# GpSimd's order of work in an expert loop: the scatter's index column after the next gather instead of before it

### What does this kernel compute?

```python
def expert_dispatch(u, eid, gates, w_g, w_u, w_d):
    ...
    def run_block(args):
        tok, e = args
        xb = u_pad[tok]                                  # gather of the block's tokens
        hid = jax.nn.silu(xb @ w_g[e]) * (xb @ w_u[e])
        return hid @ w_d[e]
    yb = lax.map(run_block, (row_tok.reshape(nblk, MOE_BLK), blk_e)).reshape(rows, d)
    yb = yb * row_gate[:, None].astype(yb.dtype)
    return jnp.zeros((n + 1, d), yb.dtype).at[row_tok].add(yb)[:n]   # sums per token
```

### What was edited?

In the loop GpSimd's order was gather (block i+3), scatter (block i), copy of `ix_y` for block i+1. So the copy of `ix_y`, with its wait for the scatter's landing, stood ahead of the gather of the next turn. Now the loop's order is gather (i+4), copy of `ix_y` (i+1), scatter (i+1), with one gather and one scatter taken out ahead of the loop and one copy behind it. The table's entry for the loop's length is one smaller, since GpSimd's loop runs one turn less; the other engines add one to it and run as before.

```diff
-        then(dve.tensor_scalar(row[:, 3:4], block_end[:, EXP - 1:EXP], -2.0, None, ALU.add))
+        then(dve.tensor_scalar(row[:, 3:4], block_end[:, EXP - 1:EXP], -3.0, None, ALU.add))
...
+    def blocks_less_3(eng):
+        return eng.value_load(table[0:1, 3:4], min_val=EXP - 3, max_val=MOSTBLK - 3)
+
     def blocks_less_2(eng):
-        return eng.value_load(table[0:1, 3:4], min_val=EXP - 2, max_val=MOSTBLK - 2)
+        return blocks_less_3(eng) + 1
...
         gather(2)
-        most = blocks_less_2(pool)
-        with pool.Fori(0, most - 1) as i:
-            gather(i + 3)
-            add_to_h2(i)
+        gather(3)
+        add_to_h2(0)
+        less_3 = blocks_less_3(pool)
+        most = less_3 + 1
+        with pool.Fori(0, less_3 - 1) as i:
+            gather(i + 4)
             list_y(i + 1)
+            add_to_h2(i + 1)
+        list_y(less_3)
         copy_list(most, ix_a, tail_listed)
         copy_list(most + 1, ix_b, tail_listed)
-        add_to_h2(most - 1)
+        add_to_h2(less_3)
```

### What does the profiler show before the change?

How to read it: one execution, slowest core, us unless ns; L and a number is a source line. 1 busy time by engine, 2 the same in 40 slices (tenths; PEclk the granted TensorE clock), 3 DMA queues, 4 the chain that set the end, 5 groups by cost and what they waited for, 6 DMA issues and landing times.

```text
span 1256.5 us, 22056 instructions
## 1 busy us (share of the span) xinstructions
PE 1189.9 (95%) x5982; PEld 1001.3 (80%) x5982; DVE 913.8 (73%) x1187; ACT 852.1 (68%) x1041; POOL 278.6 (22%) x262
## 2 busy tenths in 40 slices
PE   3999999988999999997999999999999999999994
PEld 3998888876888888886788888888887888788773
DVE  5645666547677777757988857565887888888886
ACT  6428898646665666645877856565777777777775
POOL 2130000111012111003233431322234233334240
PEclk9999999998999999998999999999999999999997
DMA  5441101235233343246899988778999999999998
GB/s 199 147 146 42 41 17 52 51 108 156 74 90 90 117 128 93 91 176 197 346 390 391 406 294 286 266 257 318 373 386 379 357 387 387 376 369 389 367 333 333
DMA packets 67394, 295.48 MB, mean 235 GB/s; under 512 B 12181, under 2 KB 22806, under 8 KB 42770
## 3 DMA queue, kind: packets, MB, share of 16 engines
q1 hardware_dynamic: 48338, 252.63, 51.7%
q0 software_dynamic: 19008, 42.31, 13.9%
HBM read 263.98 MB, written 38.14 MB: 240 GB/s over the span
## 4 chain that ended last, share of the span: by engine, by line
PE 58%; DMA 24%; issue 6%; DVE 4%; POOL 3%; ACT 2%; POOLq 2%; DVEq 0%; SPq 0%; ACTq 0%
DMA h_dram<-y_sb,ix_y 19%; PE ps L693 16%; PE ps L2230 11%; PE ps L1318 8%; PE ps L2278 6%; PE ps L1270 4%; PE ps L713 3%; DMA ex<-u_dram,ix_x 2%; PE ps L1235 2%; POOL ix_x L2136 2%; PE ps L1246 2%; POOLq L2062 2%; PE ps L1296 1%; PE ps L2217 1%; DMA z_a<-h_dram,ix_a 1%
## 5 line engine op out<-in xcount | busy, mean ns | idle before, releaser
L2435 DVE TENSOR_TENSOR d_lo<-raw_w_down,d_hi 128x2048 fp32r<-128x2048 f32 x62 | 139.4, 2289 | 49.1 <-ACT d_hi L2328 49.1
L2435 DVE TENSOR_TENSOR g_lo<-raw_w_gate,g_hi 128x2048 fp32r<-128x2048 f32 x64 | 144.1, 2289 | 23.2 <-ACT g_hi L2328 23.1
L2435 DVE TENSOR_TENSOR u_lo<-raw_w_up,u_hi 128x2048 fp32r<-128x2048 f32 x64 | 144.3, 2289 | 15.5 <-ACT u_hi L2328 15.3
L2328 ACT ACTIVATE g_hi<-raw_w_gate 128x2048 fp32r<-128x2048 f32 x64 | 119.9, 1912 | 11.0 <-issue 6.9
L2328 ACT ACTIVATE u_hi<-raw_w_up 128x2048 fp32r<-128x2048 f32 x64 | 119.5, 1908 | 8.4 <-DMA raw_w_up<-in_w_up 8.3
L693 PE MATMUL ps<-h_hi,w_hi 128*128 128x432 f32 x336 | 122.9, 366 | 0.3 <-DVE h_lo L561 0.3
L693 PE MATMUL ps<-h_lo,w_hi 128*128 128x432 f32 x336 | 120.3, 358 | 0.0
L693 PE MATMUL ps<-h_hi,w_lo 128*128 128x432 f32 x336 | 120.0, 357 | 0.0
L2328 ACT ACTIVATE d_hi<-raw_w_down 128x2048 fp32r<-128x2048 f32 x62 | 115.6, 1907 | 1.1 <-DMA raw_w_down<-in_w_down 1.1
L2278 PE MATMUL ps<-d_hi,hid_hi 128*128 128x512 f32 x272 | 111.1, 408 | 0.3 <-DVE hid_lo L2464 0.3
L2278 PE MATMUL ps<-d_lo,hid_hi 128*128 128x512 f32 x272 | 107.5, 395 | 0.0
(11 more groups left out here) (344 smaller groups left out, 2719.1 us busy)
## 6 DMA issues: line engine op xcount, KB each, us to landing
raw_w_gate<-in_w_gate SPq DMA_DIRECT2D x64, 1024.0 KB, 9.6
raw_w_up<-in_w_up SPq DMA_DIRECT2D x64, 1024.0 KB, 9.1
raw_w_down<-in_w_down SPq DMA_DIRECT2D x62, 1024.0 KB, 10.6
k_win<-k_dram POOLq DMA_DIRECT2D x20, 384.0 KB, 4.6
w_raw<-in_w_in SPq DMA_DIRECT2D x14, 512.0 KB, 3.7
xh<-in_x SPq DMA_DIRECT2D x10, 512.0 KB, 3.3
h_dram<-xh SPq DMA_DIRECT2D x10, 512.0 KB, 4.8
u_dram<-u SPq DMA_DIRECT2D x10, 512.0 KB, 5.9
```

The lines of the kernel that those rows point to most:

```text
L2328: act.activation(hi[c][:, :], raw[c][:, :], ACT.Copy).then_inc(hi_done, 1)
L2435: dve.tensor_tensor(lo[c][:, :], raw[c][:, :], hi[c][:, :].bitcast(F32), ALU.subtract).then_inc(lo_done, 1)
```

### What were the times without the change?

| what | value |
|---|---|
| median of 3 runs | 1265.56 us (1254.9 to 1268.62) |
| the profiled execution's own time | 1258.19 us |
| its span | 1256.5 us |
| granted TensorE clock, mean | 0.987 |
| busy: TensorE, VectorE, ScalarE, GpSimd | 1189.9, 913.8, 852.1, 278.6 us |
| chain that ended last, by engine | PE 58%, DMA 24%, issue 6%, DVE 4%, POOL 3% |
| of it, the landing of the scatter | 19% |
| GpSimd's idle time before the copies of `ix_y`, until the scatter landed | 325.2 us in 32 waits |

### What was predicted before the run?

TensorE was taken to bound the expert loop, stopping for late gathers. 1265.56 us, less 24.2 us of stops, plus 5 us for late weights, gave about 1246 us, range 1234 to 1260 us.

### Faster or slower?

The edit hardly moved the run time (-0.46%).

The changed kernel took 1256.82 us (median of 20 runs, 1250.95 to 1260.51) against 1262.51 us before (20 runs, 1254.9 to 1268.99). The ratio is 0.9954 with a 95% interval of 0.9937 to 0.9971: 5.7 us or 0.46% faster. The forecast was 1246 us, 19.6 us under the 1265.56 us that it started from. The profiled execution took 1257.82 us, its span is 1256.2 us; that of before had 1258.19 and 1256.5 us. The two profiles are thus nearly as long as each other, and what they show is not the size of the gain but what moved.

What follows compares the result with a forecast made beforehand.

Steps and rivals of the forecast that it cites:

- the scatter's landing made the gather late: GpSimd, expert loop: without the scatter's landing and its column's copy ahead, the gather can start some 5 us sooner.
- nearly all of 24.2 us should go: TensorE's 23 stops before the gathered tile's transposes, 24.2 us in all, should nearly all vanish with the earlier gather.
- late weights would take back 5 us: Without the stops, weights may arrive late in some blocks; 5 us was taken off the gain for this.
- 357 to 389 GB/s could rise by 5% because one slice had 406: Late slices must move about 5% more, some 397 GB/s on average; the highest slice had 406.
- the new place of the column for the sums would do no harm: On GpSimd, the column moved behind the gather's issue has time there, as the sums it scales come later.
- The way to a slower kernel that was named: Late column for the sums holds ScalarE's scaling and weight splits, some 1 us in half the blocks, about 1280 us.

### Why the prediction named the right mechanism and over three times the gain

**The main cause of the measured outcome.** Before, GpSimd's round in the expert loop was a chain that fed itself: a scatter was issued, landed 12.2 us later (median), two index columns were copied, the gather was issued, and the next scatter followed. From 896.00 to 1140.80 us, 13 such rounds took 18.83 us each on average, where TensorE needs 18.13 us for a turn, and in none of them did GpSimd wait for TensorE's transposes; so a round that came out long held TensorE. Five turns of 19.1 to 20.4 us make up 8.6 us of the 10.6 us that the 32 turns of the loop lost in that profile. The change takes the gather out of that round: it now starts 3.1 us after the start of the transposes that free its tile instead of 10.1 us, and all waits for it vanish from the loop. The gain is small because little was to be had: TensorE's own turn is only a little shorter than the old round, and in two profiles of before the 32 turns took 591.26 and 586.60 us, 10.6 and 6.0 us more than the 580.65 us of TensorE's pace. The change brought 5.7 us. With one of six weight loads for each expert left out of both kernels, so that ScalarE waited for weights under 2 us in the loop of either, the new order brought about the same: 1248.67 us against 1254.50 us, 5.8 us.

**That the scatter's landing made the gather late: right.** The prediction had the gather stand behind the scatter's landing and a copy on GpSimd, and start some 5 us sooner without them. In the turns compared it started 7.0 us sooner. The pair of runs with one of six weight loads for each expert left out shows that the order does it: in the old order 32 turns took 587.98 us, in the new one 580.65 us. A further copy ahead of each gather cost the kernel before 8.3 us; the changed one took 2 to 4 us more, and its loop shows no wait for the gather. So the gather was on the path there and has room now. The landing is not the whole of it: all seven turns over 19.8 us in three profiles of the old order (two of the kernel before, one with that load left out) hold a gather whose issue took 3.07 to 3.17 us instead of 1.05 us.

**That nearly all of 24.2 us should go: the step that failed.** The 24.2 us were read from one line as TensorE's idle time. They are the sum of two rows for one engine, 14.8 us on its queue of weight loads and 9.5 us on its queue of matrix multiplies, which stopped for the same late gathers, and some of the stops lay ahead of the loop. Counted by the turns, the stops in the loop were worth 10.6 us in that profile and 6.0 us in another; counted by the times of the two orders with hardly a weight late, 5.8 us. The term was about two to four times too large.

**That late weights would take back 5 us: the lateness came, the size is not shown.** Weights did come late after the change: with one load in six left out, the changed kernel took 1248.67 us instead of 1256.82 us, and its profile was 4.3 us shorter in the loop and 4.1 us shorter behind the last transposes. But this is not what the weights took back of the gain. The same load left out made the kernel before faster too, from 1260.9 to 1254.50 us, and the gain of the new order was 5.8 us without that load and 5.7 us with it. What all the loads together take back no run separates. Where the profiles lose time is not only the loop: the work behind it (the last scatter, reading the sums back, the last normalisation) stands behind the same DMA engines. The last scatter was issued at 1209.69 us instead of 1212.81 us, but landed after 8.5 us instead of 6.1 us, and most of the lead of the loop was gone. These two profiles differ by 0.3 us in all, so the microseconds of the 5.7 us cannot be read off them.

**That 357 to 389 GB/s could rise by 5% because one slice had 406: too hopeful.** From 880 to 1200 us the kernel before moved 378 GB/s and the changed one 382, with ScalarE waiting for weights; with all loads in place no profile shows more than 382 GB/s there. At 333 GB/s, with the load left out, it waited for next to none. The busy share of the DMA engines does not tell the two apart (1.02 and 0.97); the time from issue to landing does: the up weights took 9.1 us before, 12.6 us after the change, 7.4 us with the lighter load (medians). The Trainium skill, Perfetto Trace Analysis, section "Identifying the Most-Contended Engine", says that with 16 DMA engines occupancy misleads; by these two shares, the trace agrees.

**That the new place of the column for the sums would do no harm: right.** Its copy grew from 0.70 to 1.96 us (medians), and ScalarE waited for it 1.7 us in the whole kernel, before 8.0 us. The way to a slower kernel that was named, this copy holding up ScalarE, did not occur; with a further copy on GpSimd ahead of each gather the wait was 7.8 us.

**Luck in the starting point.** The forecast of 1246 us started from 1265.56 us, the median of three runs; twenty runs of the same kernel gave 1262.51 us. From there the same sum gives about 1243 us, and the measured 1256.82 us is 13.5 us above it instead of 10.8 us: the spread of three runs hid some 3 us of the miss.

### What carries over to other kernels?

Before a wait is priced, look at the period: what each turn takes beyond the pacing engine's own turn, added up over all turns, is the most that removing the wait can give, and rows of two queues of one engine must not be added. When a wait is taken out of a loop in which the DMA engines are busy all the time, ask what lands last next, and also behind the loop: judge it by the time from issue to landing, not by the busy share. What the next limit takes back of a gain is measured by easing it in both kernels, not in the changed one alone. A chain that returns to its own start on a helper engine (here scatter, landing, copy, gather, scatter) is to be cut as soon as its round comes near the pace of the main engine, and the order in its queue may be enough to cut it.

### What was not expected of the hardware?

GpSimd's copies of an index column took up to twelve times as long, and the gather's issue three times as long, beside certain work of VectorE. In the kernel before, on VectorE and GpSimd (timeline):

```profile
1076.58 4.48 DVE L2435 TENSOR_TENSOR u_lo<-raw_w_up,u_hi 128x2048 fp32r<-128x2048 f32 x2
...
1078.85 2.26 POOL L2136 COPY ix_x<-lists 128x2 int32 x1
...
1081.96 4.49 DVE L2435 TENSOR_TENSOR d_lo<-raw_w_down,d_hi 128x2048 fp32r<-128x2048 f32 x2 [0.89 <-ACT d_hi L2328]
1082.01 3.17 POOL L2150 DMA_INDIRECT ex<-u_dram,ix_x  x1 [0.90 <-POOL ix_x L2136]
```

The copy ended at 1081.11 us, 0.05 us after the second of VectorE's two subtractions (1081.06 us), and took 2.26 us; at its free moment the same copy takes 0.18 to 0.19 us. The gather's issue, begun 0.05 us after the start of another subtraction, took 3.17 us; its median is 1.05 us. The three longest turns of the kernel before (20.39, 20.18 and 19.85 us) each hold a gather's issue of 3.11 to 3.17 us; in that of 20.39 us, from 940.65 us, it began 0.11 us after the start of a subtraction. In the new order the gather's copy mostly falls into a moment in which VectorE does something else (0.54 us on average from 880 to 1200 us, before 1.63 us). The Trainium skill, SBUF — State Buffer, section "SBUF: two separate sides", says that GpSimd and VectorE share a pair of ports as an exclusive lock, taken by a VectorE operation with two inputs in SBUF against a GpSimd operation that reads there. The subtractions have two such inputs, and the trace agrees: 2.26 us beside one, 0.19 us without. That the lock is the cause was not tested by a run of its own.
